# Gate and up units of the gated MLP as interleaved pairs of accumulations on four PSUM banks

**Trace summary.** The page is one execution under the profiler, slowest core; times in us unless marked ns, Lnnn a source line. Parts: engine busy times, 40 slices in busy tenths (PEclk is TensorE's granted clock), DMA queues, the critical chain, the costliest instruction groups (busy, mean ns, idle before and its releaser), DMA issues.

```text
span 1326.0 us, 16016 instructions
## 1 busy us (share of the span) xinstructions
PE 1298.2 (98%) x6234; PEld 1055.8 (80%) x6234; DVE 851.9 (64%) x1149; ACT 486.7 (37%) x742; POOL 618.1 (47%) x288
## 2 busy tenths in 40 slices
PE   7999999999999999999999999999999999999999
PEld 4878777777888888888878887867878888888887
DVE  7879885846888207776237799676477760377721
ACT  6333446645223212223334234466442232122220
POOL 2986452145444434443468764412454444444442
PEclk9999999999999999999999999999999999999999
DMA  6232321023333323333232223201333333232332
GB/s 218 80 96 65 90 84 42 25 84 108 95 98 106 109 85 95 96 96 110 82 110 81 87 62 93 86 24 41 103 96 97 100 114 103 80 96 96 107 109 86
DMA packets 40939, 120.48 MB, mean 91 GB/s; under 512 B 6433, under 2 KB 10657, under 8 KB 40865
## 3 DMA queue, kind: packets, MB, share of 16 engines
q1 hardware_dynamic: 40864, 119.46, 28.7%
HBM read 114.20 MB, written 2.10 MB: 88 GB/s over the span
## 4 chain that ended last, share of the span: by engine, by line
PE 91%; DVE 5%; ACT 2%; issue 1%; DMA 0%; SPq 0%; DVEq 0%
PE bank L493 28%; PE bank L506 27%; PE bank L498 26%; ACT G L1032 1%; PE bank L495 1%; PE bank L685 1%; DVE soft L1507 1%; DVE G L1516 1%; DVE G L1515 1%; PE bank L519 1%; PE bank L726 1%; PE bank L652 1%; PE bank L585 1%; PE bank L600 1%; DVE ssum L1144 1%
## 5 line engine op out<-in xcount | busy, mean ns | idle before, releaser
L354 POOL TENSOR_TENSOR wl<-raw,wh 128x1024 fp32r<-128x1024 f32 (+3 forms) x208 | 507.1, 2439 | 666.5 <-ACT wh L861 394.3
L861 ACT ACTIVATE wh<-raw 128x1024 fp32r<-128x1024 f32 (+3 forms) x208 | 218.6, 1052 | 277.4 <-PE bank L498 240.3
L493 PE MATMUL bank<-xl,wh 128*128 128x512 f32 x1152 | 304.5, 402 | 0.0
L506 PE MATMUL bank<-xh,wl 128*128 128x512 f32 x1152 | 286.8, 390 | 0.0
L498 PE MATMUL bank<-xh,wh 128*128 128x512 f32 x1120 | 276.9, 389 | 0.0
L493 PEld LDWEIGHTS bank<-xl,wh 128*128 128x128 f32 x1152 | 214.5, 188 | 56.2 <-issue 12.8
L506 PEld LDWEIGHTS bank<-xh,wl 128*128 128x128 f32 x1152 | 215.2, 188 | 44.2
L498 PEld LDWEIGHTS bank<-xh,wh 128*128 128x128 f32 x1120 | 210.2, 188 | 44.2
L1178 DVE TENSOR_TENSOR x<-x,bank 128x512 f32<-128x512 f32 x64 | 43.9, 686 | 228.1 <-PE bank L506 228.1
L493 PE MATMUL bank<-ml,wh 128*128 128x512 f32 x512 | 136.8, 393 | 3.3 <-ACT rbc L1042 3.3
L506 PE MATMUL bank<-mh,wl 128*128 128x512 f32 x512 | 127.5, 389 | 0.0
(11 more groups left out here) (290 smaller groups left out, 1250.5 us busy)
## 6 DMA issues: line engine op xcount, KB each, us to landing
raw<-in_w_gu SPq DMA_DIRECT2D x88, 512.0 KB, 3.5
raw<-in_w_in SPq DMA_DIRECT2D x52, 512.0 KB, 3.6
raw<-in_w_dn SPq DMA_DIRECT2D x32, 704.0 KB, 4.1
raw<-in_w_ol SPq DMA_DIRECT2D x16, 384.0 KB, 3.1
raw<-in_w_oe SPq DMA_DIRECT2D x16, 256.0 KB, 2.6
x<-in_x SPq DMA_DIRECT2D x8, 256.0 KB, 7.2
raw<-in_w_first SPq DMA_DIRECT2D x4, 512.0 KB, 5.4
out_x<-x SPq DMA_DIRECT2D x8, 256.0 KB, 4.5
```

The lines of the kernel that those rows point to most:

```text
L354: tt(wl[:, p, 0:cols], raw[:, p, 0:cols], wh[:, p, 0:cols].bitcast(F32), ALU.subtract).then_inc(wl_full, 1)
L493: mm(bank[b][:, :], wh[:, p, k * P:(k + 1) * P], lo[:, k, :], start=(k == 0), stop=False)
L506: w = mm(bank[b][:, :], wl[:, p, k * P:(k + 1) * P], hi[:, k, :], start=False, stop=(k == K - 1))
L861: fn(wh[:, p, 0:cols], raw[:, p, 0:cols], ACT.Copy).then_inc(wh_full, 1)
```

**Timings so far.**

| | value |
|---|---|
| median of 3 runs | 1327.35 us (1327.19 to 1329.11) |
| profiled execution, its own time | 1327.91 us |
| its span | 1326.0 us |
| PE (matmul) busy | 1298.2 us, 98% |
| VectorE busy | 851.9 us, 64% |
| GpSimd busy | 618.1 us, 47% |
| ScalarE busy | 486.7 us, 37% |
| chain that ended last | PE 91%, DVE 5%, ACT 2%, issue 1% |
| granted TensorE clock, mean | 1.0 of full speed |
| bytes moved | 120.48 MB, mean 91 GB/s |

**Computes.**

```python
def reference(x, ...):
    for l in range(DEPTH):
        h = rmsnorm(x, ln1_g[l])
        ...
        x = x + mixed @ w_out[l]

        h2 = rmsnorm(x, ln2_g[l])
        g = causal_dwconv(h2 @ ffn_w_gate[l], ffn_conv_w[l])
        x = x + (jax.nn.silu(g) * (h2 @ ffn_w_up[l])) @ ffn_w_down[l]
    return x
```

**Patch.** A new function `unit_pair` runs the gate and the up unit of one tile together. It waits for `wh` of both, then issues the products of the two units in turns, each unit on its own bank, so that both units finish with the pair's last two matmuls. `wh` of both is released with the last two of the first 32 matmuls; `wl` of both is waited for before the last 16. Successive pairs use banks 0 and 1, then banks 2 and 3, and VectorE reads from those banks. The first two units of each layer's first half stay single, and so do the down units. The streams of ScalarE, GpSimd and the DMA queue are as before.

```diff
+            def unit_pair(b, K, hi, lo, out):
+
+                g = [next(number) for _ in range(2)]
+                pe.wait_ge(wh_full, g[1] + 1)
+                for i in range(2):
+                    claim(b + i, out)
+                for x_part in (lo, hi):
+                    for k in range(K):
+                        for i in range(2):
+                            w = mm(bank[b + i][:, :], wh[:, i, k * P:(k + 1) * P], x_part[:, k, :],
+                                   start=(k == 0 and x_part is lo), stop=False)
+                            if k == K - 1 and x_part is hi:
+                                w.then_inc(wh_free, 1)
+                pe.wait_ge(wl_full, g[1] + 1)
+                for k in range(K):
+                    for i in range(2):
+                        w = mm(bank[b + i][:, :], wl[:, i, k * P:(k + 1) * P], hi[:, k, :], start=False, stop=(k == K - 1))
+                        if k == K - 1:
+                            w.then_inc(unit_done, 1)
@@
                 unit(0, KD, xh, xl, unit_out, xk_ready)
                 rms_sum()
                 unit(1, KD, xh, xl, unit_out)
-                units(2 * FHALF - 2, KD, xh, xl, unit_out)
+                for i in range(1, FHALF):
+                    unit_pair(2 * (i % 2), KD, xh, xl, unit_out)
                 units(8, FHALF, mh, ml, resid, hid_ready)
-                units(2 * FHALF, KD, xh, xl, unit_out)
+                for i in range(FHALF):
+                    unit_pair(2 * (i % 2), KD, xh, xl, unit_out)
                 units(8, FHALF, mh, ml, resid, hid_ready)
@@
             def ffn_tile(l, half, i):
-                n = scaled(pad[:, 0, 4:4 + T], 0)
+                n = scaled(pad[:, 0, 4:4 + T], 2 * (i % 2))
                 w0 = half * FHALF * 3
                 dve.wait_ge(unit_out, n)
                 taps(G[:, 0, :], 0, [par_of(l, "ffw", i * 3 + (w0 + k)) for k in range(3)]).then_inc(g_ready, 1)
-                n = scaled(G[:, 2, :], 1)
+                n = scaled(G[:, 2, :], 2 * (i % 2) + 1)
                 dve.wait_ge(g_silu, nth(g_silu))
                 dve.wait_ge(unit_out, n)
                 tt(G[:, 3, :], G[:, 1, :], G[:, 2, :], MUL).then_inc(h_ready, 1)
```

**Effect.** Run time went up by 25.4%.

The kernel after takes 1664.95 us (1662.46 to 1668.48) against 1327.27 us before, measured beside it: a ratio of 1.2544, 95% interval 1.252 to 1.2568, 338 us slower. The profiled execution has a span of 1666.5 us at a mean granted clock of 0.924.

The account below looks back on a forecast made before the run. The prediction took TensorE to bound the MLP. Pauses of 236 us, 10 us ahead of the down units and 6 us at first pairs summed to 252 us, 1579 us; with 60 us for the clock it forecast 1635 us, range 1570 to 1680.

Parts of the forecast that it names:

- That there is a pause, and why: Between gate and up pairs: TensorE waits for the second weight rounding behind ScalarE's silu, about 6.2 us with the restart.
- The number of pauses: Between gate and up pairs: 9 in a first half, 10 in a second, 38 in two layers, 236 us.
- The clock: Matmuls behind the pauses run slow as TensorE's clock falls: 60 us, given 65%; without it about 1580 us.
- The passage to the down units: Ahead of the down units: last tile's chain of 9.4 us against 6.8 us of matmuls, 2.6 us four times, 10 us.
- The first pair of each layer: At each layer's first gate and up pair: a wait of some 3 us, 6 us in all.
- Alternating banks: In the pairs' matmuls: each might shorten by a few ns; 10 ns on 2016 matmuls would be 20 us back.

**Why the prediction was right.**

The kernel became 338 us slower because the gate unit of each tile, run in turns with the up unit, ends 5.4 us later, together with its pair. Behind its end stand scaling, convolution and silu, and behind the silu, in ScalarE's program order, the rounding of the next pair's second weight slab, without which the next pair can't start. TensorE, which had been busy for 98% of the span, lost 6.15 us at each of 38 places (5.78 us of it are idle time in the profile, the rest is the restart), 234 us in all, and the clock that fell in these pauses cost 73 us more.

Point by point:

- **That there is a pause, and why.** Forecast from the timeline of before: 6.0 us from a gate unit's end to the end of the rounding, laid bare. In the profile after, TensorE's wait for the rounding is 221.5 us in all (38 times 5.78 us and twice 0.87 us), and the period of a pair grew from 10.88 us to 17.03 us where the clock was held up by extra matmuls in the pause: 6.15 us each. Moving that rounding ahead of the silu alone brought 1665 us down to 1355.5 us, with turns and banks kept. Giving up the turns alone, with the joint wait and the ScalarE order kept, brought it to 1371.4 us. So it takes both, the late gate unit and the order of ScalarE's stream.
- **The number of pauses.** 38, as forecast: 38 x 6.15 = 234 us, against 236 us.
- **The clock.** The forecast of 1635 us holds 60 us for slow matmuls behind the pauses, at 65%; this was its author's estimate, with the idle start, a loss of 1.8 us, as its only measured case. No run shows a term of 60 us; what the runs showed in its place is 73 us. The clock fell: behind a pause of 6.1 us the granted clock was 0.52 for 6.4 us, and 1.00 for the next 16 matmuls. With 24 extra matmuls in each pause the kernel took 1592.2 us, 73 us less, at a clock of 0.994. That is 1.9 us a pause, and in all of them: behind every one of the 38 the first 16 matmuls took 5.1 to 6.6 us, against 3.8 us with the pauses filled. So the term was 13 us short.
- **The passage to the down units.** This term was too small. The forecast was a chain of 9.4 us behind the last pair of a half, 2.6 us of it bare, four times, and nothing behind it: 10 us. The chain took 11.0 us. One step of the convolution took 2.89 us instead of 2.02 us, the rounding of the larger down slab 1.37 us instead of 1.05 us, and the last split 3.25 us instead of the 0.69 us of a short one, while the product took only 0.69 us instead of 2.77 us; both long VectorE steps ran while GpSimd worked on a down slab (3.21 us and 3.16 us). The waits were 3.1 us each, 12.4 us in all. A wait of 0.6 us ahead of the first down unit of each half (2.4 us in all) was not in the forecast, and neither was the clock, which fell behind all four waits and cost 1.6 us each. Together that is some 21 us. With the second rounding moved ahead of the silu, the waits were again 12.4 us, and three of the four were followed by a fall of the clock that cost 1.6 to 2.8 us.
- **The first pair of each layer.** Forecast 3 us each, measured 0.87 us each. This term was too large.
- **Alternating banks.** The possible gain of some ns a matmul is not there: 32 matmuls in turns on two banks took 7.25 us, 227 ns each, and 8 in a row on one bank took 1.81 us, 226 ns each.

The forecast sum without the clock was 1579 us. With the pauses filled the kernel took 1592 us, but 8.7 us of that are still slow matmuls behind the four waits ahead of the down units; an estimate without any fall of the clock is therefore 1583 us. The likeliest time, 1635 us, was 30 us low: 13 us in the clock behind the pauses, 11 us in the passages to the down units, less 4 us for the first pairs, and the rest in restarts and small waits such as that of a second half's first pair for two banks at once (0.9 us, twice) and in a fall of the clock in the attention stage (some 1.6 us). The time stayed within the range of 1570 to 1680 us.

**What to carry to other kernels.**

Running two accumulations in turns cost TensorE nothing by itself here (227 ns a matmul in turns on two banks, 226 ns in a row on one), but it moves the end of the first one to the end of both; look in the timeline for what begins at that end, and in the programs of the other engines for what stands behind it in program order, above all the preparation of TensorE's next operand. If the next operand can be prepared before the results are waited for, put it first: here moving that one line took 309 of the 338 us away. Price a new pause on TensorE as its length plus the slow matmuls behind it, a third more in this kernel (73 us on 234 us).

**What the runs showed of the hardware.**

TensorE's idle start, 8.5 to 9.7 us, was followed by matmuls at about half speed. The granted clock reads 1.00 there, so it is the time of a single matmul that shows it, 0.43 us against 0.23 us later. In the kernel before (chain of waits, start us, us, what):

```profile
11.81 0.43 PE bank L493
...
13.67 0.23 PE bank L493
```

Pauses much shorter than the idle start were followed by a lower granted clock. The length alone did not decide it:

- In the kernel after, all four waits of 3.1 us ahead of the down units were followed by a granted clock of 0.65 over 4.9 us.
- With the second rounding moved ahead of the silu, the waits there were 3.46 us once and 2.99 us three times. Behind the first the clock was 0.52 over 6.1 us; behind one of those of 2.99 us it stayed at 1.00, behind the other two it was 0.50 over 6.1 us and 0.66 over 5.0 us.
- A wait of 2.0 to 2.2 us that stands at the same place of the attention stage in all five kernels left the clock at 1.00 in two of them (the kernel before and the one with filled pauses) and was followed by 0.57 to 0.59 over 4.0 us in the other three. That cost 1.5 to 1.6 us in a stage that no edit touched.
- The 0.64 us pauses of the kernel that runs gate and up one after the other left it at 1.00.

Behind the 6.15 us pauses the loss differed from pair to pair, 1.2 to 2.9 us by the periods of 18.3 to 19.9 us against 17.03 us.

A convolution step of VectorE (128x512, two inputs in SBUF) took 0.75 us in the kernel before. With the second rounding moved ahead of the silu, GpSimd worked beside it on two slabs in a row, and the same step took 2.77 us. It cost nothing between pairs, as VectorE still had time to spare there.
